# Output projection in the order of token tiles, and norm, transposes, logits and top four done per token tile

### What is the reference?

```python
x = x + g1 * merge_branches(o_r, gr, o_a, gate_r, gate_a, w_ret_o[i], w_attn_o[i], w_out[i])   # last step: y @ w_out
...
h = rms_norm(x, norm2) * (1 + sc2) + sh2
logits = h @ w_router + b_router
top_v, top_i = lax.top_k(logits, 4)
comb = sum(one_hot(top_i, 32) * softmax(top_v)[..., None])
for e in range(32):                      # w1[e]: 1024 x 2048, w2[e]: 1024 x 1024
    a = h @ w1[e] + b1[e]
    gate, up = min(a[:, :1024], 7), clip(a[:, 1024:], -7, 7)
    acc += comb[:, e] * ((gate * sigmoid(1.702 * gate) * (up + 1)) @ w2[e] + b2[e])
x = x + g2 * acc
```

### Which lines change?

The four tiles of the output projection are taken token tile by token tile instead of column by column. The second norm of each token tile is applied as soon as its own sum of squares is there, the transposes of h2 take four blocks of one token tile instead of two blocks of both, and logits and top four are done once for each token tile. The first selection matrix is built right behind the ranks, ahead of combT on VectorE, and TensorE waits for all reads of the first part behind the first gather instead of ahead of it.

```diff
@@ -129,11 +129,12 @@
     plan += [(("ada", 11), "act")]
     plan += [(("yT", j), "dve") for j in range(4)]
     plan += [(("bc", j), "act") for j in range(6)]
-    plan += [(("out", c, t), "dve") for c in range(2) for t in (2, 3)]
+    plan += [(("out", c, t), "dve") for t in (2, 3) for c in range(2)]
 
     plan += [(("ada", 10), "act")]
-    plan += [(("h2T", j), "act") for j in range(4)]
-    plan += [(("logits",), "dve"), (("bc", 6), "act"), (("bc", 7), "act")]
+    for t in range(2):
+        plan += [(("h2T", t, j), "act") for j in range(2)] + [(("logits", t), "dve")]
+    plan += [(("bc", 6), "act"), (("bc", 7), "act")]
     plan += [(("rank",), "dve"), (("combT",), "dve")]
     return plan
 
@@ -698,9 +699,9 @@
                     done(act.activation(bc[:, j // 2, (j % 2) * CW:(j % 2 + 1) * CW], bank_of(name)[:], ACT.Copy))
                 elif kind == "h2T":
                     full(act, name)
-                    j = name[1]
-                    done(act.activation(h2T[:, 2 * j:2 * j + 2, :], bank_of(name)[:].rearrange("p (a b) -> p a b", b=SEQ),
-                                        ACT.Copy))
+                    _, t, j = name
+                    done(act.activation(h2T[:, 4 * j:4 * j + 4, t * P:(t + 1) * P],
+                                        bank_of(name)[:].rearrange("p (a b) -> p a b", b=P), ACT.Copy))
 
                 if name == ("proj", "qa", 0, 2):
 
@@ -736,10 +737,10 @@
                     act.activation(junk2[:], x1[:, t, :], ACT.Square, accum_out=stat[:, 2 * t:2 * t + 1]) \
                         .then_inc(squares, 1)
                     std(2 * t, 1)
-                if name == ("logits",):
-                    for t in range(2):
-                        act.wait_ge(neg_top, t + 1)
-                        act.activation(comb[:, t, :], lp[:, t, 0:E], ACT.Exp, bias=route[:, t:t + 1]).then_inc(expl, 1)
+                if kind == "logits":
+                    t = name[1]
+                    act.wait_ge(neg_top, t + 1)
+                    act.activation(comb[:, t, :], lp[:, t, 0:E], ACT.Exp, bias=route[:, t:t + 1]).then_inc(expl, 1)
 
 
             def gather_read(e):
@@ -792,6 +793,14 @@
             def second_norm(t):
                 dve.scalar_tensor_tensor(h2[:, t, :], h2[:, t, :], stat[:, 2 * t + 1:2 * t + 2], bc[:, 1, :],
                                          ALU.mult, ALU.add).then_inc(h2_ready, 1)
+
+            def build_onehot(i, e):
+
+                dve.tensor_copy(now_rank[:], rank[:, :, bass.ds(i, 1)]).then_inc(columns_ready, 1)
+                dve.wait_ge(columns_ready, e + 1)
+                for t in range(2):
+                    dve.tensor_scalar(onehot[:, t, :], slot_no[:, 0:CAP], now_rank[:, t, :], None,
+                                      ALU.is_equal).then_inc(onehot_ready, 1)
 
             calls = [0]
 
@@ -1006,24 +1015,25 @@
                     else:
                         st.link(ins)
                 elif kind == "logits":
+                    t = name[1]
+                    if t == 0:
+                        dve.wait_ge(in_late, 80)
+                        dve.wait_ge(h2_ready, 2)
+                        st.link(dve.memset(lp[:], -3.0e38))
+                        st.link(dve.memset(rep[:], -3.0e38))
                     full(dve, name)
-                    dve.wait_ge(in_late, 80)
-                    st.link(dve.memset(lp[:], -3.0e38))
-                    st.link(dve.memset(rep[:], -3.0e38))
-                    lg = bank_of(name)[:, 0:2 * E].rearrange("p (t e) -> p t e", e=E)
-                    done(dve.tensor_tensor(lp[:, :, 0:E], lg, br_b[:].unsqueeze(1).broadcast_to([P, 2, E]), ALU.add))
+                    done(dve.tensor_tensor(lp[:, t, 0:E], bank_of(name)[:, 0:E], br_b[:], ALU.add))
                     was_read(dve, name)
-                    for t in range(2):
-                        ins = dve.max(out=top[:, t, :], in_=lp[:, t, :])
-                        st.link(ins)
-                        dve.tensor_scalar(route[:, t:t + 1], top[:, t, 0:1], -1.0, None, ALU.mult).then_inc(neg_top, 1)
-
-                        st.link(dve.tensor_copy(rep[:, t, 0:TOPK], top[:, t, 0:TOPK]))
-                        st.link(dve.match_replace(out=lm[:, t, :], in_to_replace=rep[:, t, :], in_values=lp[:, t, :],
-                                                  imm_value=-3.2e38))
-                    dve.tensor_tensor(chosen[:], lm[:, :, 0:E], lp[:, :, 0:E], ALU.not_equal).then_inc(chosen_ready, 1)
-                    dve.wait_ge(chosen_ready, 1)
-
+                    st.link(dve.max(out=top[:, t, :], in_=lp[:, t, :]))
+                    dve.tensor_scalar(route[:, t:t + 1], top[:, t, 0:1], -1.0, None, ALU.mult).then_inc(neg_top, 1)
+
+                    st.link(dve.tensor_copy(rep[:, t, 0:TOPK], top[:, t, 0:TOPK]))
+                    st.link(dve.match_replace(out=lm[:, t, :], in_to_replace=rep[:, t, :], in_values=lp[:, t, :],
+                                              imm_value=-3.2e38))
+                    dve.tensor_tensor(chosen[:, t, :], lm[:, t, 0:E], lp[:, t, 0:E], ALU.not_equal).then_inc(chosen_ready, 1)
+                    if t == 0:
+                        continue
+                    dve.wait_ge(chosen_ready, 2)
                     dve.wait_ge(expl, 2)
                     st.link(dve.tensor_tensor(comb[:], comb[:], chosen[:], ALU.mult))
                     st.link(dve.tensor_reduce(route[:, 2:4], comb[:], AX.X, ALU.add))
@@ -1038,6 +1048,8 @@
                     done(dve.scalar_tensor_tensor(rank[:], rk, 1.0, chosen[:], ALU.add, ALU.mult))
                     was_read(dve, name)
                     dve.tensor_scalar(rank[:], rank[:], -1.0, None, ALU.add).then_inc(rank_ready, 1)
+                    dve.wait_ge(rank_ready, 1)
+                    build_onehot(0, 0)
                 elif kind == "combT":
                     full(dve, name)
 
@@ -1073,13 +1085,10 @@
 
 
                     t = name[2] - 2
-                    if t:
-                        second_norm(0)
                     dve.wait_ge(x1_ready, t + 1)
                     dve.wait_ge(squares, 4 + 2 * RH + t + 1)
                     rsqrt(2 * t, 1, D, lambda: dve.tensor_tensor(h2[:, t, :], x1[:, t, :], bc[:, 2, :], ALU.mult))
-                    if t:
-                        second_norm(1)
+                    second_norm(t)
 
 
             def wait_apart(semaphore, value):
@@ -1087,14 +1096,6 @@
                 dve.wait_ge(semaphore, value)
                 if not isinstance(value, int):
                     dve.nop(nofuse=True)
-
-            def build_onehot(i, e):
-
-                dve.tensor_copy(now_rank[:], rank[:, :, bass.ds(i, 1)]).then_inc(columns_ready, 1)
-                dve.wait_ge(columns_ready, e + 1)
-                for t in range(2):
-                    dve.tensor_scalar(onehot[:, t, :], slot_no[:, 0:CAP], now_rank[:, t, :], None,
-                                      ALU.is_equal).then_inc(onehot_ready, 1)
 
             def build_spread(i, e):
 
@@ -1143,7 +1144,7 @@
                         dve.wait_ge(spread_ready, 2 * e)
                         dve.tensor_scalar(rank[:], rank[:], -float(CAP), None, ALU.add).then_inc(shifted, 1)
                         wait_apart(shifted, p)
-                    build_onehot(i, e)
+                        build_onehot(i, e)
                 if u < E - 1:
 
                     wait_apart(x_full, e + 1)
@@ -1399,24 +1400,23 @@
                         was_read(pe, ("yT", 3))
                     tile(name, lambda ps: product(ps, yH, yL, CHUNK_OF[("out", c_)], slice((t - 2) * P, (t - 1) * P)))
                 elif kind == "h2T":
-                    j = name[1]
-                    pe.wait_ge(h2_ready, 2)
-                    tile(name, lambda ps: turn(ps, [h2[:, t, (2 * j + k) * P:(2 * j + k + 1) * P]
-                                                    for k in range(2) for t in range(2)]))
+                    _, t, j = name
+                    pe.wait_ge(h2_ready, t + 1)
+                    tile(name, lambda ps: turn(ps, [h2[:, t, (4 * j + k) * P:(4 * j + k + 1) * P] for k in range(4)]))
                 elif kind == "logits":
+                    t = name[1]
                     pe.wait_ge(in_late, 80)
 
                     def emit(ps):
-                        for t in range(2):
-                            for k in range(KB):
-                                if t == 0 and k % 2 == 0:
-                                    was_read(pe, ("h2T", k // 2))
-                                last = pe.matmul(ps[:, t * E:(t + 1) * E], h2T[:, k, t * P:(t + 1) * P], wr_sb[:, k, :],
-                                                 start=k == 0, stop=k == KB - 1)
+                        for k in range(KB):
+                            if k % 4 == 0:
+                                was_read(pe, ("h2T", t, k // 4))
+                            last = pe.matmul(ps[:, 0:E], h2T[:, k, t * P:(t + 1) * P], wr_sb[:, k, :],
```

(9 more changed lines are left out.)

### What does the profiler show before the change?

One profiled execution on the slowest core, in us unless ns is written; L12 is line 12 of the kernel. 1 busy time (PEld: TensorE's weight loads), 2 busy tenths in 40 slices (PEclk: granted clock), 3 DMA queues, 4 the chain that ended last, 5 costly groups with the idle time before them and its releaser, 6 DMA issues.

```text
span 1542.1 us, 18730 instructions
## 1 busy us (share of the span) xinstructions
PE 1481.2 (96%) x7068; PEld 827.8 (54%) x7068; DVE 514.5 (33%) x1038; ACT 372.2 (24%) x526; POOL 55.3 (4%) x37
## 2 busy tenths in 40 slices
PE   4999999999989999999999999999999999999996
PEld 4777777878777865444434434444444444334332
DVE  5786434513556661121221211211212212211212
ACT  6654455334555441100100100000000000000000
POOL 0101031103000000000000000000000000000000
PEclk9899999999999986999999999999999999999999
DMA  9633113062567576999999999999999999999996
GB/s 345 234 109 109 55 55 109 28 218 68 209 222 273 205 308 261 386 420 422 421 422 422 422 422 422 421 422 422 422 422 422 422 422 422 422 422 422 421 421 284
DMA packets 100655, 491.78 MB, mean 319 GB/s; under 512 B 9272, under 2 KB 9917, under 8 KB 51422
## 3 DMA queue, kind: packets, MB, share of 16 engines
q1 hardware_dynamic: 100608, 491.15, 79.1%
HBM read 490.07 MB, written 1.05 MB: 318 GB/s over the span
## 4 chain that ended last, share of the span: by engine, by line
PE 72%; DMA 11%; SPq 7%; DVE 5%; ACT 3%; issue 2%; DVEq 0%; ACTq 0%
PE bank L1462 21%; PE bank L1473 10%; DMA wx<-in_w_exp_in 9%; SPq L521 7%; PE bank L1239 7%; PE bank L1241 7%; PE bank L1240 7%; PE bank L1452 6%; PE bank L1502 3%; DVE wl L786 2%; PE bank L1256 2%; PE bank L1344 2%; DMA wx<-in_w_exp_out 2%; PE bank L1484 2%; PE bank L1332 1%
## 5 line engine op out<-in xcount | busy, mean ns | idle before, releaser
L1462 PE MATMUL bank<-wx,xg 128*64 128x512 f32 x2048 | 472.8, 601 | 9.6 <-DMA wx<-in_w_exp_in 7.5
L1462 PEld LDWEIGHTS bank<-wx,xg 128*64 128x64 f32 x2048 | 137.8, 137 | 289.8 <-issue 258.5
L1473 PE MATMUL bank<-wx,act_t 128*64 128x512 f32 x1024 | 232.4, 596 | 1.2 <-DMA wx<-in_w_exp_out 1.2
L786 DVE TENSOR_TENSOR wl<-raw,wh 128x2048 fp32r<-128x2048 f32 x78 | 176.7, 2310 | 48.7 <-ACT wh L551 48.7
L1239 PE MATMUL bank<-wh,hH 128*128 128x512 f32 x416 | 172.9, 416 | 6.4 <-DVE wl L786 4.2
L760 ACT ACTIVATE a_sb<-bank 128x512 f32<-128x512 f32 x32 | 19.1, 597 | 642.6 <-PE bank L1462 642.6
L1241 PE MATMUL bank<-wh,hL 128*128 128x512 f32 x416 | 163.7, 393 | 0.0
L1240 PE MATMUL bank<-wl,hH 128*128 128x512 f32 x416 | 163.4, 393 | 0.0
L551 ACT ACTIVATE wh<-raw 128x2048 fp32r<-128x2048 f32 x78 | 144.8, 1904 | 46.2 <-PE bank L1241 41.1
L1473 PEld LDWEIGHTS bank<-wx,act_t 128*64 128x64 f32 x1024 | 70.5, 137 | 133.7 <-issue 125.0
L1166 DVE COPY a_sb<-bank 128x512 f32<-128x512 f32 x32 | 22.1, 691 | 353.6 <-PE bank L1462 353.6
(11 more groups left out here) (216 smaller groups left out, 1188.4 us busy)
## 6 DMA issues: line engine op xcount, KB each, us to landing
wx<-in_w_exp_in SPq DMA_DIRECT2D x256, 1024.0 KB, 25.9
wx<-in_w_exp_out SPq DMA_DIRECT2D x128, 1024.0 KB, 26.2
raw<-in_w_in SPq DMA_DIRECT2D x38, 1024.0 KB, 7.4
raw<-in_w_ada SPq DMA_DIRECT2D x24, 1024.0 KB, 7.9
raw<-in_w_ret_o SPq DMA_DIRECT2D x8, 1024.0 KB, 7.1
raw<-in_w_attn_o SPq DMA_DIRECT2D x4, 1024.0 KB, 7.5
raw<-in_w_out SPq DMA_DIRECT2D x4, 1024.0 KB, 6.3
rows<-in_x SPq DMA_DIRECT2D x1, 1024.0 KB, 9.6
```

The lines of the kernel that those rows point to most:

```text
L786: dve.tensor_tensor(wl[n % 8][:], raw[n % 8][:], wh[n % 4][:].bitcast(f32), ALU.subtract) \
L1462: last = pe.matmul(banks[4 + c][half * HALF:(half + 1) * HALF, :], xg[:, k, :], wx[slot_of(m)][:, half * FF + c * CW:half * FF + (c + 1) * ...
L1473: last = pe.matmul(banks[6][half * HALF:(half + 1) * HALF, :], act_t[:, 2 * c + s, :], wx[slot_of(m)][:, s * D + half * CW:s * D + (half + ...
```

### How fast was the old version?

| what | value |
|---|---|
| median of 3 runs | 1542.27 us (1539.32 to 1545.02) |
| profiled execution | 1543.92 us, span 1542.1 us |
| TensorE busy | 1481.2 us (96%) |
| VectorE / ScalarE busy | 514.5 us (33%) / 372.2 us (24%) |
| HBM read | 490.07 MB |
| VectorE begins to read the four output tiles | 555.38, 560.79, 567.21, 572.39 us |
| second norm of token tile 1 ends | 578.66 us |
| first gather begins | 593.47 us |
| first expert matmul begins | 607.6 us |

### Faster or slower?

The kernel now needs 0.58% more time.

The changed kernel takes 1552.47 us (median of 5 runs, 1551.72 to 1553.12) against 1545.02 us (5 runs, 1539.32 to 1545.64): ratio 1.0058, 95% interval 1.0039 to 1.0077. It is slower by 6 to 12 us.

A forecast was written before the change was run, and what follows sets the result against it. The prediction took the expert weight stream, with saturated transfers, to set the end, so the start of the first expert matmuls counts; 8.2 - 3.7 - 1.3 = 3.2 us later gave 1545.5 us, range 1540 to 1551.

The forecast's parts named there:

- VectorE is held until 572.8 us: Last modulation chunk's split: its high half waits for the third output tile, about 566.2, holding VectorE until 572.8 us.
- the second norm ends 8.2 us later: Norm of token tile 1, after that of token tile 0: predicted to end at 586.9 instead of 578.7 us.
- Only half of the transposes and logits remain behind the second norm: Work after the second norm: predicted to fall from 7.1 us to about 3.4, entered in the sum as 3.7 us.
- The selection matrix, built earlier: Before gather: the first selection matrix no longer waits for the combT reads, predicted to save about 1.3 us.
- Gather and the bias matmuls behind it keep 7.06 and 7.12 us: Ahead of the expert matmuls: both predicted to keep these times at a granted clock of 0.50.
- A full clock there: Gather at 3.71 instead of 7.06 us, bias about half: 7 us less, about 1538 us; faster by over 0.5%: 0.06.
- The stream of expert weights passes the shift on whole: Late part of the span: the whole 3.2 us delay was predicted to reach the end.
- The sum: Net delay predicted from norm, transposes and logits, and selection matrix: 8.2 - 3.7 - 1.3 = 3.2 us later.
- Slower by over 0.5%: Outcome for the whole kernel, given a chance of 0.10, against 0.84 for within 0.5%.

### Why was the prediction wrong?

**The main cause of the measured loss is the place of one weight split.** With the output tiles taken token tile by token tile, the high half of the last modulation chunk's split has to wait for the third of the four output tiles, and it still stands ahead of the reading of the second. VectorE executes in program order, so it stood idle for 11.44 us, then split for 4.49 us, and only then read that tile. The norm of token tile 1 ended 8.06 us later, at 586.72 us instead of 578.66. With the split alone moved behind the third tile, the changed kernel took 1539.98 us instead of 1552.47; with the four tiles put back in the order of columns and the rest of the change kept, it took 1541.31 us; with the new order of the tiles alone on the kernel before, it took 1550.94 us, ratio 1.0054 (1.0033 to 1.0075), against 1.0058 for the whole change.

The prediction named this mechanism and most of its sizes. Point by point:

- *VectorE is held until 572.8 us, and the second norm ends 8.2 us later.* Right: it read the second tile at 572.62 us, and the norm ended 8.06 us later. The Trainium skill, page "PSUM — Partial Sum Buffer", section "Engine vs sequencer instructions", says that the queues of ScalarE, VectorE and GpSimdE are strictly first in, first out; the trace agrees: the second tile was full near 560.7 us (in the kernel before VectorE read its second tile at 560.79 us) and went unread until 572.62 us, while the split ahead of it waited for ScalarE.
- *Only half of the transposes and logits remain behind the second norm, so 3.7 us are given back.* **This is the step that failed.** It took half of the 7.1 us that 16 transposes and 32 logits matmuls took before, and so kept their price for each matmul. In the kernel before, 16 transposes ran in one piece just ahead of the logits; the granted clock was 0.50 from 580 to 582 us and 0.90 and 0.96 in the two stretches behind it (that is, mostly 2.4 GHz), and 32 logits matmuls took 3.67 us. In the changed kernel 8 transposes, 3.53 us of idle time, 16 logits matmuls, 8 transposes and 16 logits matmuls all ran at 0.50 (1.2 GHz). The first group of logits took 3.60 us and kept TensorE until 588.24 us, 1.5 us past the end of the norm; the second took 3.54 us instead of 1.8. These 3.3 us are the miss of this step: the logits ended 7.70 us later than before, so 0.36 us were given back and not 3.7. With the transposes of token tile 1 done three times over, 24 in one run, the clock was 1.00 at the second group and it took 1.77 us (one execution). With TensorE kept busy instead ahead of the second norm, by 32 more matmuls of the last modulation chunk, the first group took 2.58 us but the second stayed at 3.54 us. The Trainium skill, page "TensorE: Matmul & The Clock Gate", section "What's actually happening", puts it so: "the default state is throttled, and activity releases the throttle"; the trace agrees in part. The clock fell to 0.50 behind 3.53 us of idle time in the kernel before, and it rose with 16 or 24 transposes in one run; but from 588 to 614 us of the changed kernel TensorE was busy by the profile and the clock stayed at 0.50.
- *The selection matrix, built earlier, saves about 1.3 us.* Right: from the end of the logits to the start of gather (the matmuls that collect the first expert's tokens) it was 7.63 us before and 6.42 us after, 1.2 us less. With the order of the tiles alone changed it stayed at 7.65 us.
- *Gather and the bias matmuls behind it keep 7.06 and 7.12 us at the clock of 0.50.* Right, to the hundredth. A full clock there, which the prediction named as the strongest way to a faster kernel, did not come about in any run.
- *The stream of expert weights passes the shift on whole.* Right as far as can be measured: the first expert matmul came 6.49 us later and the medians lie 7.45 us apart; the 1.4 us that the profiled execution lost behind it are within the 933.7 to 935.9 us that the part from there to the end took in the seven profiled kernels.

The sum was 8.2 - 3.7 - 1.3 = 3.2 us; by the traces it is 8.06 - 0.36 - 1.21 = 6.49 us. The forecast of 1545.5 us added the sum to 1542.27 us, the median of three runs before; five runs have a median of 1545.02 us. Of the 7.0 us between 1545.5 and the measured 1552.47, the failed step makes 3.3, the base 2.75, and about 1 is not accounted for. With the step right and the old base the forecast would have been 1548.8 us, inside the range, so the range was missed by the step and the base together. Slower by over 0.5% had been given a chance of 0.10.

### What carries over to other kernels?

When the order of tiles changes, list for each in-order engine what stands ahead of the tile that should now be read early, and what that waits for: here one split, placed for the old order, turned a change that gains 3.5 us against 1543.51 us into one that loses over 7 against 1545.02 us.
